# Gate and up products of two feed-forward layers: seven half-size products of summed operands in place of eight

## What was changed

In both layers the first four gate-and-up units stay as they were (their input is now kept in `xu_h`, `xu_l`). From the fifth chunk on, a unit is a product of a 2 x 2 block matrix of weights (gate and up columns, inner size in two halves of 512) with a 2 x 2 block matrix of the normalised input (inner halves, token halves of 256). It is made of seven half-size products, each of 4 blocks of the inner size and 256 tokens, three matmuls each: 84 matmuls of 256 columns in place of 48 of 512.

The four sums of input blocks are made once a layer, in `operands`: VectorE normalises, GpSimd sums, ScalarE and VectorE split into high and low. The four sums of weights are made by GpSimd for every unit. `wh` and `wl` are filled by 512 columns for each product, four products ahead. VectorE adds the seven results to the four blocks of gate and up, 256 columns at a time. The hidden chunks are kept 12 at a time, and the down projection is done in two parts: over the first 12 chunks, after chunk 11, and over the other 10 at the end, each part added to `hT`. The stream of weights is put in that order.

Apart from that, two small matmuls of each head of the first mixer contract over all 128 partitions of `rows_t` and `sel` in place of 48, both cleared first.

```diff
+FAST = ("ffn0", "ffn1")
+PLAIN, CUT = 4, 12
+GROUPS = ((PLAIN, CUT), (CUT, FC))
+TOK = SEQ // 2
+
+
+def product_order():
+
+    order = []
+    for first, last in GROUPS:
+        order.append((first, 0))
+        for n in range(first, last):
+            order += [(n, 1), (n, 2), (n, 3), (n, 4)]
+            if n + 1 < last:
+                order.append((n + 1, 0))
+            order += [(n, 5), (n, 6)]
+    return order
+
+
+PRODUCTS = product_order()
+FAST_UNITS = FC - PLAIN
+COUNT = {p: sum(k < 6 for _, k in PRODUCTS[:i + 1]) for i, p in enumerate(PRODUCTS)}
...
+LEAD = 4
+BANKS = 6
...
+            part_h = sb("part_h", [P, CUT, SEQ], F32R, fast)
+            part_l = sb("part_l", [P, CUT, SEQ], F32R, fast)
+            t_h = sb("t_h", [P, 4, 4, TOK], F32R, fast)
+            t_l = sb("t_l", [P, 4, 4, TOK], F32R, fast)
+            wsum = sb("wsum", [P, 2, SEQ], F32, fast)
+            fork = sb("fork", [P, 3, TOK], F32, fast)
...
+        def weights_of(f, k):
+            half = (U0[FAST[f]] + (k > 3)) % 2
+            return half, slice(SEQ * (k % 4), SEQ * (k % 4) + SEQ)
...
+        def source_of(f, n, k):
+            s = fast_unit(FAST[f], n) % 2
+            if k in (2, 4):
+                return wsum[:, 1 if k == 2 else 0, :]
+            q = {0: 0, 1: 1, 3: 2, 5: 1, 6: 3}[k]
+            return raw[:, s, SEQ * q:SEQ * q + SEQ]
...
@@ -390,10 +470,10 @@
 
                 r, n0 = RESID[OUT_OF[name]], RELEASED[name]
                 for c in range(KC):
-                    if c < KC - 1:
+                    if c < KC - 1 and name not in FAST:
                         act.wait_ge(x_released, n0 + c + 1)
                     act.wait_ge(resid_added, 8 * r + c + 1)
-                    act.activation(xh[:, c, :], hT[:, c, :], ACT.Copy, scale=v(gain, c)).then_inc(xhi_made, 1)
+                    act.activation((xu_h if name in FAST else xh)[:, c, :], hT[:, c, :], ACT.Copy, scale=v(gain, c)).then_inc(xhi_made, 1)
...
+                def operands(kc):
+                    for i, (c, src) in enumerate(((kc, ssq), (kc + 4, sq))):
+                        act.wait_ge(normed, fast_count(normed, f, 2 * kc + i + 1))
+                        act.activation(xh[:, c, :], src[:, :], ACT.Copy).then_inc(operand_hi, 1)
+                    act.wait_ge(tokens_summed, fast_count(tokens_summed, f, 4 * kc + 4))
+                    act.activation(t_h[:, :, kc, :], t_sum, ACT.Copy).then_inc(operand_hi, 1)
+
+                def hi(n, k):
+                    u = fast_unit(name, n)
+                    half, w = weights_of(f, k)
+                    if k in (0, 1, 6):
+                        act.wait_ge(raw_landed[u % 2], 16 * (u // 2) + 16)
+                    else:
+                        act.wait_ge(weights_summed, fast_count(weights_summed, f, 4 * (n - PLAIN) + {4: 1, 2: 2, 3: 3, 5: 4}[k]))
+                    if n in (PLAIN, CUT):
+                        act.wait_ge(units_used, u - 1 if k < 4 else u)
+                    elif k == 6:
+                        act.wait_ge(units_used, u)
+                    else:
+                        act.wait_ge(prod_done, fast_count(prod_done, f, COUNT[n - 1, k]))
+                    act.activation(wh[:, half, w], source_of(f, n, k), ACT.Copy).then_inc(hi_made if k == 6 else part_hi, 1)
...
+                def products(first, last):
+                    order = [p for p in PRODUCTS if first <= p[0] < last]
+                    for p, (n, k) in enumerate(order):
+                        if p and order[p - 1][1] == 0:
+                            copy_out(order[p - 1][0])
+                        if p + LEAD < len(order):
+                            hi(*order[p + LEAD])
+                        if k == 2 and n > first:
+                            hidden(n - 1)
+                        elif k == 4:
+                            silu_left(n)
+                        elif k == 6:
+                            silu_right(n)
+                        if (n, k) == (last - 1, 5):
+                            act.wait_ge(prod_done, fast_count(prod_done, f, COUNT[n, 3]))
+                            split_hi(fast_unit(name, n) + 1)
+                    hidden(last - 1)
+
+                split_hi(u0 + 1)
+                make_rstd(STATS[name])
+                gate_up(0)
+                operands(0)
+                gate_up(1)
+                operands(1)
+                operands(2)
+                gate_up(2)
+                operands(3)
+                for k in range(LEAD):
+                    hi(PLAIN, k)
+                gate_up(3)
+                products(PLAIN, CUT)
+                for i in range(5):
+                    split_hi(u0 + CUT + i + 1)
+                for k in range(LEAD):
+                    hi(CUT, k)
+                products(CUT, FC)
...
+                def gate_up(n):
+                    dve.wait_ge(units_used, u0 + n + 1)
+                    b = 2 * (n % 2)
+                    dve.tensor_tensor(scaled[:, :, :], ps[:, b:b + 2, :], rstd[:, :].unsqueeze(1).to_broadcast([P, 2, SEQ]), ALU.mult).then_inc(gu_made, 1)
+                    if n < 2:
+                        split_lo(u0 + n + 2)
+                    gated(n)
+                    hidden_lo(n)
...
+                def operands(kc):
+                    if kc:
+                        dve.wait_ge(operand_hi, fast_count(operand_hi, f, 3 * kc))
+                        dve.wait_ge(operand_lo, fast_count(operand_lo, f, 3 * kc))
+                    for c, to in ((kc, ssq), (kc + 4, sq)):
+                        dve.scalar_tensor_tensor(to[:, :], hT[:, c, :], v(gain, c), rstd[:, :], ALU.mult, ALU.mult).then_inc(normed, 1)
+                    for i, (c, src) in enumerate(((kc, ssq), (kc + 4, sq))):
+                        dve.wait_ge(operand_hi, fast_count(operand_hi, f, 3 * kc + i + 1))
+                        dve.tensor_tensor(xl[:, c, :], src[:, :], xh[:, c, :].bitcast(F32), ALU.subtract).then_inc(operand_lo, 1)
+                    dve.wait_ge(operand_hi, fast_count(operand_hi, f, 3 * kc + 3))
+                    dve.tensor_tensor(t_l[:, :, kc, :], t_sum, t_h[:, :, kc, :].bitcast(F32), ALU.subtract).then_inc(operand_lo, 1)
+
+                def lo(n, k):
+                    half, w = weights_of(f, k)
+                    if k == 6:
+                        dve.wait_ge(hi_made, fast_unit(name, n) + 1)
+                    else:
+                        dve.wait_ge(part_hi, fast_count(part_hi, f, COUNT[n, k]))
+                    dve.tensor_tensor(wl[:, half, w], source_of(f, n, k), wh[:, half, w].bitcast(F32), ALU.subtract).then_inc(lo_made if k == 6 else part_lo, 1)
...
+                def up_right(n):
+                    dve.wait_ge(prod_done, fast_count(prod_done, f, COUNT[n, 4]))
+                    dve.wait_ge(prod_made, FC * f + n)
+                    dve.wait_ge(*added(f, n, 3))
+                    dve.tensor_tensor(scaled[:, 1, TOK:], fork[:, 2, :], result_of(n, 4), ALU.add).then_inc(combined, 1)
+                    dve.tensor_tensor(fork[:, 1, :], fork[:, 1, :], result_of(n, 4), ALU.add).then_inc(combined, 1)
...
+                def products(first, last):
+                    order = [p for p in PRODUCTS if first <= p[0] < last]
+                    for p, (n, k) in enumerate(order):
+                        if p + LEAD < len(order):
+                            lo(*order[p + LEAD])
...
+                split_lo(u0 + 1)
+                dve.wait_ge(rstd_made, STATS[name] + 1)
+                gate_up(0)
+                operands(0)
+                gate_up(1)
+                operands(1)
+                operands(2)
+                gate_up(2)
+                operands(3)
+                for k in range(LEAD):
+                    lo(PLAIN, k)
+                gate_up(3)
+                products(PLAIN, CUT)
+                for i in range(6):
+                    if i < 5:
+                        split_lo(u0 + CUT + i + 1)
+                    else:
+                        for k in range(LEAD):
+                            lo(CUT, k)
+                    for c in ends_in(CUT, i):
+                        if c % 4 < 3:
+                            dve.wait_ge(half_chunk, fast_count(half_chunk, f, c - c // 4 + 1))
+                        else:
+                            dve.wait_ge(units_used, u0 + CUT + i + 1)
+                        dve.tensor_tensor(hT[:, c, :], hT[:, c, :], ps[:, 4 + c % 2, :], ALU.add).then_inc(half_added, 1)
+                products(CUT, FC)
...
+            dve.memset(sel[:, :, :, :].bitcast(F32), 0.0).then_inc(ba_rows, 1)
...
-            dve.memset(rows_r[:, :].bitcast(F32), 0.0).then_inc(ba_rows, 1)
+            dve.memset(rows_t[:, :].bitcast(F32), 0.0).then_inc(ba_rows, 1)
...
+            def ffn_sums(f):
+
+                name = FAST[f]
+                for kc in range(4):
+                    pool.wait_ge(normed, fast_count(normed, f, 2 * kc + 2))
+                    if kc:
```

(259 more changed lines are left out.)

55 lines of the change are left out of this document (40 added, 15 removed).

## The computation

```python
D_MODEL, SEQ = 1024, 512
D_FF = -(-8 * D_MODEL // (3 * 256)) * 256      # 2816

def swiglu(x, w_gu, w_down):
    g, u = jnp.split(x @ w_gu, 2, axis=-1)
    return (jax.nn.silu(g) * u) @ w_down

# for layer in range(2):
    h = h + swiglu(rms_norm(h, ffn_norm[layer]), ffn_w_gu[layer], ffn_w_down[layer])
```

## Baseline

| | |
|---|---|
| measured, median of 3 (lowest to highest) | 2226.51 us (2226.42 to 2226.81) |
| profiled execution, its own time | 2228.03 us |
| its span in the trace | 2226.2 us |
| granted TensorE clock, mean | 0.999 |
| TensorE matmul busy | 2192.4 us, 98% |
| weight load (overlaps matmul) | 1797.3 us, 81% |
| VectorE busy | 1110.1 us, 50% |
| ScalarE busy | 928.0 us, 42% |
| GpSimd busy | 306.3 us, 14% |
| chain that ended last | TensorE 93%, VectorE 4%, ScalarE 2%, issue 1% |

### One profiled run, no edit

How to read it: one execution, slowest core, us unless ns; L and a number is a source line. 1 busy time by engine, 2 the same in 40 slices (tenths; PEclk the granted TensorE clock), 3 DMA queues, 4 the chain that set the end, 5 groups by cost and what they waited for, 6 DMA issues and landing times.

```text
span 2226.2 us, 28380 instructions
## 1 busy us (share of the span) xinstructions
PE 2192.4 (98%) x11050; PEld 1797.3 (81%) x11050; DVE 1110.1 (50%) x1415; ACT 928.0 (42%) x1260; POOL 306.3 (14%) x255
## 2 busy tenths in 40 slices
PE   9999999999999999999999999999999999999998
PEld 6788888788888888877888888878778778888887
DVE  6655656454443333455444433266666665555522
ACT  5444555342222234565422222255565554444312
POOL 0111112210000110002200001200111034222211
PEclk9999999999999999999999999999999999999999
DMA  3311111122222222211222222331221222222221
GB/s 137 114 58 39 52 44 39 57 95 94 95 98 103 100 77 95 76 38 38 96 97 105 98 95 95 116 111 58 72 72 39 72 91 99 96 99 104 97 95 57
DMA packets 31631, 184.35 MB, mean 83 GB/s; under 512 B 3105, under 2 KB 7713, under 8 KB 11313
## 3 DMA queue, kind: packets, MB, share of 16 engines
q1 hardware_dynamic: 29520, 175.42, 22.5%
q0 software_dynamic: 2016, 7.60, 1.0%
HBM read 178.78 MB, written 7.37 MB: 84 GB/s over the span
## 4 chain that ended last, share of the span: by engine, by line
PE 93%; DVE 4%; ACT 2%; issue 1%; DMA 0%; POOL 0%; DVEq 0%; SPq 0%; POOLq 0%; ACTq 0%
PE ps L1851 26%; PE ps L1853 25%; PE ps L1852 25%; PE ps L2094 2%; PE ps L2582 1%; PE ps L2088 1%; PE ps L2565 1%; PE ps L2525 1%; PE ps L2357 1%; PE ps L2592 1%; PE ps L2397 1%; PE ps L2115 1%; DVE wl L992 0%; DVE sq L1540 0%; PE ps L2172 0%
## 5 line engine op out<-in xcount | busy, mean ns | idle before, releaser
L1851 PE MATMUL ps<-xh,wh 128*128 128x512 f32 x1872 | 758.2, 405 | 2.8 <-POOL xl L1801 2.1
L1853 PE MATMUL ps<-xh,wl 128*128 128x512 f32 x1872 | 731.2, 391 | 0.0
L1852 PE MATMUL ps<-xl,wh 128*128 128x512 f32 x1872 | 730.2, 390 | 0.0
L382 ACT ACTIVATE wh<-raw 128x2048 fp32r<-128x2048 f32 x142 | 271.8, 1914 | 542.8 <-PE ps L1853 542.5
L992 DVE TENSOR_TENSOR wl<-raw,wh 128x2048 fp32r<-128x2048 f32 x142 | 327.7, 2308 | 320.2 <-ACT wh L382 320.2
L1851 PEld LDWEIGHTS ps<-xh,wh 128*128 128x128 f32 x1872 | 352.2, 188 | 80.9 <-issue 14.4
L1853 PEld LDWEIGHTS ps<-xh,wl 128*128 128x128 f32 x1872 | 351.5, 188 | 75.4
L1852 PEld LDWEIGHTS ps<-xl,wh 128*128 128x128 f32 x1872 | 352.5, 188 | 69.9 <-issue 4.8
L1851 PE MATMUL ps<-hid_h,wh 128*128 128x512 f32 (+1 forms) x550 | 212.0, 385 | 0.0
L1853 PE MATMUL ps<-hid_h,wl 128*128 128x512 f32 (+1 forms) x550 | 210.7, 383 | 0.0
L1852 PE MATMUL ps<-hid_l,wh 128*128 128x512 f32 (+1 forms) x550 | 208.8, 380 | 0.0
(11 more groups left out here) (368 smaller groups left out, 2852.7 us busy)
## 6 DMA issues: line engine op xcount, KB each, us to landing
raw<-in_stream SPq DMA_DIRECT2D x158, 1024.0 KB, 4.8
hankd<-tabd SPq DMA_DIRECT2D x1, 3072.0 KB, 17.2
hank<-hankd POOLq DMA_DIRECT2D x4, 768.0 KB, 5.1
hT<-in_xT SPq DMA_DIRECT2D x4, 512.0 KB, 6.4
keepd<-hT POOLq DMA_DIRECT2D x1, 2048.0 KB, 10.2
hT<-keepd POOLq DMA_DIRECT2D x8, 256.0 KB, 4.6
out<-hT SPq DMA_DIRECT2D x8, 256.0 KB, 2.6
raw<-in_stream SPq DMA_DIRECT2D x2, 512.0 KB, 8.5
```

Source lines behind the costliest of these rows:

```text
L382: act.activation(wh[:, s, :], raw[:, s, :], ACT.Copy).then_inc(hi_made, 1)
L1851: pe.matmul(out, w_hi, a_hi, start=start, stop=False)
L1852: pe.matmul(out, w_hi, a_lo, start=False, stop=False)
L1853: return pe.matmul(out, w_lo, a_hi, start=False, stop=stop)
```

## Forecast, written ahead of the run

TensorE was taken to bound the kernel, with VectorE idle over 4 us in each unit. The terms -36 + 24 + 12 + 6 gave +6 us, about 2233 us, range 2208 to 2258.

## Timing with the edit

Run time went up by 3.2%.

The changed kernel takes 2297.74 us (median of 4, 2297.37 to 2298.55) against 2226.66 us before in the same comparison: 1.0317 times the time, 95% interval 1.0305 to 1.0329, or 71 us more. The profiled execution has a span of 2296.0 us against 2226.2, at a mean granted clock of 0.988 against 0.999.

A forecast was written before the change was run, and what follows sets the result against it.

The forecast's parts named there:

- Matmuls, 36 us saved: In each of 36 units, 84 matmuls of 256 columns take 9.9 us, 1.0 us less: 36 us removed.
- changes between products and down projection: Each change between products and down projection costs about 1 us while buffers refill, 6 us in all.
- Contention, put at 12 us: In each unit, GpSimd sums and VectorE's SBUF work hardly overlap, 10.2 us against TensorE's 9.9: 0.3 us a unit, 12 us.
- The start of a layer: Four rounds of input operands run one behind another, leaving TensorE idle 12 us in each layer, 24 us together.
- The bad case: In the units, sums and subtractions exclude each other with gaps; a unit takes 11 us, the end is near 2258 us.

## Afterwards

### Why the prediction was wrong

The prediction was 2233 us, and the changed kernel took 2297.7, 71 us more than the kernel before. The main cause of the 71 us is that GpSimd's four sums of weights per unit hold up VectorE, by 2.7 us in a unit of 11.7, and TensorE then waits for VectorE's results. With these sums cut to 8 columns the kernel took 2229.2 us, 68.5 us less. With the sums cut and four full additions of unread data put on GpSimd instead, it took 2302.3 us. Second comes the start of each layer: with one round of input operands made in place of four it took 2258.2 us, 39.5 us less. With both removed it took 2196.0 us, 31 us less than the 2227.2 of the kernel before.

**Matmuls, 36 us saved: nearly held.** The prediction took 84 matmuls of 256 columns at 0.117 us for 48 of 512 at 0.227, 9.9 us a unit for 10.88. Where VectorE keeps up, units follow every 9.99 us, which makes 32 us for 36 units. With sums and rounds removed the whole kernel gained 31 us; the 128-partition matmuls alone gave 2.9 of that, so some 4 us go to the changes between products and down projection and to the start. The prediction had 6 for the changes.

**Contention, put at 12 us: this step failed, and it made most of the miss of 65 us.** Contention here is GpSimd's sums and VectorE's two-operand work holding each other up. It measured 68.5 us with the four rounds in place and 62.2 us without (2258.2 less 2196.0). The prediction had read the right row: a GpSimd sum of 1.30 us took 3.22 beside a VectorE subtraction, so the two exclude each other. It then added up GpSimd's 5.2 us and the 5 us of VectorE's work on SBUF, compared 10.2 us with TensorE's 9.9, and called the difference of 0.3 us the cost (36 units of it are 10.8 us, not 12). That sum leaves out what else stands in VectorE's order. VectorE works in order, so a time in which GpSimd holds it up is lost to its additions from PSUM as well. One unit of the changed kernel takes 11.68 us (554.52 to 566.20). In it VectorE has some 8.0 us of work at the undisturbed durations, 1.01 us of idle time behind ScalarE, and 2.7 us of hold-up: three operations of 0.68 us grew to 1.28, 1.76 and 1.68. 8.0 + 1.0 = 9.0 would have fitted under TensorE's 9.9; 11.7 does not, and TensorE waits. That hold-up is the cause of TensorE's waits, and not that the sums themselves come late: with the four additions of unread data ScalarE waited for a sum of weights once in the first layer, 1.5 us, and the kernel was no faster. The row that the prediction read showed the exclusion with GpSimd second, where VectorE lost only 0.2 us (2.48 for 2.29). When VectorE is second it loses up to 1.1 us (1.76 for 0.68).

The Trainium skill says this rule in SBUF — State Buffer, "Who interferes with whom": a VectorE instruction with two SBUF inputs contends with a GpSimd instruction that reads SBUF, whichever is issued first holds the port, and one with at most one SBUF input, outside VectorE's two-port modes, does not contend. This case's trace agrees: the subtraction of two SBUF tiles goes from 0.68 to 1.76 us, the addition with one operand in PSUM stays at 0.41 us beside a sum. That it is GpSimd's reads and not its writes, no run here shows.

**The start of a layer, put at 12 us of idle time each, 24 in all: right in kind, too small.** The prediction gave four rounds of operands 7 us each and the evacuations between them 10 us. The rounds took 7.6 to 7.9 us (one from 480.60 to 488.46), the evacuations 9 us, and TensorE stood 14.3 us in each layer. What the estimate lacked is what comes behind an idle stretch. The granted clock fell to 1.2 GHz, and the next 22 matmuls started 0.213 us apart in place of 0.117. Then came 2.2 us of waiting for PSUM banks, since VectorE evacuates the last plain unit only behind the operands and the first rests of weights, and 22 more matmuls in 4.0 us, at a granted clock of 0.57. Added up from the trace, these are 14.3 us of idle time, 2.2 us of waiting and 3.5 us at the lower clock, 20.0 us a layer; the removal of three rounds gave 39.5 us in two layers with the sums in place and 33.2 without. No run took the lower clock away alone.

The Trainium skill's TensorE: Matmul & The Clock Gate, "HAM oscillation — how this bites in real kernels", has idle gaps of TensorE send the clock back to its lower level. The trace agrees: 0.68 granted in the gap of 14.3 us and 0.50 in the 4.6 us behind it.

**The changes between products and down projection, 6 us: about right only where VectorE keeps up.** In the changed kernel TensorE waits 3.3 us and 3.6 us in the first layer at these places, and the granted clock behind them is 0.59 (608 to 612 us) and 0.50 (790 to 794 us); with the sums of weights cut, it waits 0.6 us and the clock stays at 1.00. So this cost, too, is mostly VectorE's delay.

**The bad case was seen and priced too low.** The prediction named units of 11 us, and an end near 2258 us, as its upper bound (with 24 us for the start and 6 for the changes its own terms give 2261). The steady units took 11.7 us, and the start-up and the changes cost more as well. In the first layer, from the evacuation of its first unit to its last residual add, the changed kernel needs 387.0 us where the kernel before needs 349.3; of these 37.7 us, 25.8 are lost by the end of the first seven-product unit (19.0 with the sums of weights cut).

**What the prediction did not count: the earlier start, 3 us.** The small matmuls over 128 partitions in place of 48 took the kernel before from 2227.2 to 2224.3 us when made alone.

### What to carry to other kernels

Where a change cuts TensorE's work, write down for each helper engine all its work of one period in order, not only the part that shares something, and add to it the time for which another engine can hold it up; compare that with the new, shorter period. Moving two-operand work on SBUF to GpSimd does not relieve a busy VectorE that does the same kind of work: here 5.2 us of sums a unit cost VectorE 2.7 us. VectorE itself makes a 512-column operation on SBUF in 0.60 us from start to start (558.24 to 558.84 us), so four sums on it would cost some 2.4 us: an estimate from these rows that no run tried, and still too much for the period. And a preparation that runs in rounds through three engines needs the stretch it hides under measured against the rounds, since idle time of TensorE is paid again in clock: 3.5 us behind the 14.3 and 2.2 us of waiting here.

### What the runs showed that was not expected

- A hold-up goes both ways in one pair: beside each other, the sum grew from 1.30 to 1.72 us and the subtraction from 0.68 to 1.76 us, taking turns.
- GpSimd additions whose result nobody reads cost as much as the sums that the products need: 2302.3 against 2297.7 us.
- A contraction over 48 partitions is not cheaper than one over 128. Behind the pair of matmuls the next started 0.32 us later with 48 partitions and 0.23 us later with 128, and the kernel with 128 was 2.9 us faster over 8 heads.
